# A four-layer decoder step with prompt and paged sample attention: per-head keys with query blocks in place of the latent form

### What does this kernel compute?

```python
def mem_attend(q, mk, mv):
    s = jnp.einsum('bthd,bmhd->bhtm', q, mk).astype(jnp.float32) * MEM_SCALE
    p = jax.nn.softmax(s, axis=-1).astype(mv.dtype)
    return jnp.einsum('bhtm,bmhd->bthd', p, mv).reshape(B, T, MEM_WIDTH)

def mla_attend(q_lat, q_rope, ckv, krope, qpos, kpos):
    s = (jnp.einsum('bthc,bsc->bhts', q_lat, ckv).astype(jnp.float32)
         + jnp.einsum('bthr,bsr->bhts', q_rope, krope).astype(jnp.float32)) * MLA_SCALE
    s = jnp.where((kpos[None, :] <= qpos[:, None])[None, None], s, -1e30)
    p = jax.nn.softmax(s, axis=-1).astype(ckv.dtype)
    return jnp.einsum('bhts,bsc->bthc', p, ckv)

def mla_mix(c_q, pos, ckv, krope, g_q, w_q_up, w_k_up, w_v_up):
    q = (rmsnorm(c_q, g_q) @ w_q_up).reshape(B, T, MLA_HEADS, QK_NOPE + QK_ROPE)   # 8 heads, 128 + 64
    q_rope = rope(q[..., QK_NOPE:], pos)
    q_lat = jnp.einsum('bthd,chd->bthc', q[..., :QK_NOPE], w_k_up)                 # latent of 256
    o_lat = ...  # mla_attend, in query blocks for the prompt
    return jnp.einsum('bthc,chd->bthd', o_lat, w_v_up).reshape(B, T, MLA_WIDTH)
...
        tok = mla_mix(...) if l >= N_A_LAYERS else pool_mix(...)
        mem_o = mem_attend(q_m.reshape(B, T, MEM_HEADS, MEM_HEAD_DIM), mem_k[l], mem_v[l])
        mixed = jnp.concatenate([tok * jax.nn.silu(gate_t), mem_o * jax.nn.silu(gate_m)], axis=-1)
        x = x + mixed @ w_out[l]
```

### Which lines change?

The kernel is written anew in most of its parts:

- Prompt attention: for each head the keys (128 rows) and values are made out of the latents, for all tokens so far (steps k and v, in prepare). Queries go in blocks of 128 on the partitions, against units of up to 512 keys: two score matmuls, a row maximum by VectorE from PSUM, the exponential with that maximum as bias and the row sum as a by-product, transposes of the probabilities (four of 128 x 128), a copy of them by ScalarE, the value product (four matmuls of 128 columns), and an accumulator in SBUF that VectorE rescales from unit to unit. The causal mask is added by one matmul. Scores are made two units ahead.
- Samples: one gather brings two pages (the cache is laid as pairs of pages in rows of 640); all four samples are worked together, each on 32 partitions, with products of 32 x 256; a running maximum again.
- Memory attention: queries on the partitions, a row maximum, and probabilities transposed.
- SiLU is made of Tanh on ScalarE and (1 + tanh) times z on VectorE, the factor 0.5 folded in elsewhere.
- Reciprocals of denominators are taken of one column, not of 128 x 512.
- x is loaded and y stored transposed; weights are laid so that a partition's part is one run; the memory projection is interleaved with the first half's A layers.
- PSUM: five rotating banks and three for scores.

```diff
-    def bank(marks=1):
-        return claim('ps', rot('bank', 3), marks)
-
-    def fixed(b, marks=1):
-        return claim('ps', b, marks)
+    def ring(buf, n, marks=1):
+        return claim(buf, rot(buf, n), marks)
+
+    def bank():
+        return claim('ps', rot('bank', 5))
+
+    def sbank():
+        return claim('pS', rot('sbank', 3))
...
+                pm = [ring('Pm', 2) for _ in range(2)]
+                for p in range(2):
+                    add('mS', hf=hf, l=l, h=h, c0=c0, p=p, qm=qm, ps=sbank(), pm=pm[p])
...
+        def product_of(i):
+            PT[i] = ring('PTs', 2)
+            add('pT', j=j, i=i, p=P[i], pt=PT[i], b7=bank())
+            yield
+            add('pV', j=j, i=i, pt=PT[i], pg=pg[i], o=bank())
+            if i + 2 < nb:
+                gather(i + 2)
+        for i in range(nb):
+            kr = ring('kTs', 2)
+            ct = []
+            for b in range(NSB):
+                c = ring('cTs', 4)
+                ct.append(c)
+                add('pC', j=j, i=i, b=b, pg=pg[i][b], c=c, b7=bank())
+                if b == 1:
+                    yield
+            add('pK', j=j, i=i, pg=pg[i], c=kr, b7=bank())
+            yield
+            if i:
+                yield from product_of(i - 1)
+            P[i] = ring('Ps', 2)
+            add('pS', j=j, i=i, ct=ct, kr=kr, ps=sbank(), p=P[i])
+        yield
+        yield from product_of(nb - 1)
...
-                    def score(i):
-                        pt[i] = claim('pT', rot('pT', 3))
-                        r = i - 4 * gtc
-                        add('S', hf=hf, j=j, h=h, c0=c0, i=i, r=r, cs=128 * max(r, 0), p=pt[i], ps=bank())
-                    score(0)
-                    for i in range(last + 1):
-                        if i + 1 <= last:
-                            score(i + 1)
-                        r = i - 4 * gtc
-                        add('V', hf=hf, j=j, h=h, c0=c0, i=i, cs=128 * max(r, 0), p=pt[i], acc=acc, first=i == 0, final=i == last)
-                        between(1 + (1 if i % 4 == 0 else 0))
-                    add('olat', hf=hf, j=j, h=h, c0=c0, w=w, acc=acc, ps=bank())
...
+        def prepare(h):
+            w = ring('wsl', 2)
+            add('hload', j=j, h=h, w=w)
+            H = heads[h] = dict(kT=ring('kT', 2), v=ring('v', 2), q=[], sg=[])
+            for ci in range(2):
+                c0 = ci * 512
+                qs = ring('q', 3)
+                H['q'].append(qs)
+                add('q', hf=hf, j=j, h=h, c0=c0, w=w, q=qs, ps=bank(), pr=bank())
+                yield
+                if ci == 0:
+                    for kc in range(nkt // 4):
+                        add('k', hf=hf, j=j, h=h, kc=kc, w=w, kT=H['kT'], ps=bank(), final=kc == nkt // 4 - 1)
+                        yield
+                    for kc in range(nkt // 4):
+                        add('v', hf=hf, j=j, h=h, kc=kc, w=w, v=H['v'], ps=bank(), final=kc == nkt // 4 - 1)
+                        yield
+                sg = ring('sgB', 3)
+                H['sg'].append(sg)
+                add('qg', hf=hf, j=j, h=h, c0=c0, w=w, sg=sg, ps=bank(), th=claim('th', 0))
+                yield
+            add('wdone', w=w)
+        units = []
+        for h in range(8):
+            for qb in range(8):
+                gq = hf * 8 + qb
+                nu = gq // 4 + 1
+                for u in range(nu):
+                    units.append(dict(h=h, qb=qb, u=u, nu=nu, t0=4 * u, nk=min(4, gq + 1 - 4 * u), hf=hf, j=j,
+                                      lastq=(u == nu - 1 and qb % 4 == 3), lasth=(u == nu - 1 and qb == 7)))
...
+        def score(i):
+            x = units[i]
+            H = heads[x['h']]
+            x['p'] = ring('P', 3)
+            x["st"] = ring("stat", 6)
+            x["pst"] = units[i - 1]["st"] if x["u"] else None
+            add('S', **x, ps=sbank(), q=H['q'][x['qb'] // 4], kT=H['kT'])
+        score(0)
+        score(1)
+
+        for i in range(len(units) + 2):
+            if i < len(units):
+                x = units[i]
+                if i + 2 < len(units):
+                    y = units[i + 2]
+                    if y['h'] not in heads or (y['qb'] == 0 and y['u'] == 0 and y['h'] > 0):
+                        drain(prep)
+                        prep = prepare(y['h'] + 1) if y['h'] < 7 else iter(())
+                        hold = 3
+                    score(i + 2)
+                x['pt'] = ring('PT', 2)
+                add('T', **x, b6=bank())
...
-    cache_d = din("cache", [CACHE_ROWS, 320])
+    cache_d = din("cache", [CACHE_ROWS // 2, 640])
...
+                diag = u['u'] == u['nu'] - 1
+                pe.matmul(bank(c)[:, 0:n], qn[:, q.s, qb * 128:(qb + 1) * 128], kT[:, kc_.s, k0:k0 + n], start=True, stop=False)
+                ins = pe.matmul(bank(c)[:, 0:n], qr[:, q.s, qb * 128:(qb + 1) * 128], krT[:, k0:k0 + n], start=False, stop=not diag)
+                if diag:
+                    ins = pe.matmul(bank(c)[:, n - 128:n], identb[:], ntri[:], start=False, stop=True)
+                keys = [fullkey(c)]
+                if u['lastq']:
+                    keys.append(freekey(q))
+                if u['lasth']:
+                    keys.append(freekey(kc_))
+                ins.then_inc(*mark('pe', *keys))
...
+                for t in range(nk):
+                    ins = pe.transpose(half(b6)[:, t * 128:(t + 1) * 128], P[:, p.s, t * 128:(t + 1) * 128], idT[u['j']][:])
+                ins.then_inc(*mark('pe', fullkey(b6), freekey(p)))
...
+                product(bank(o)[:, 0:128],
+                        [(PT[:, pt.s, t * 128:(t + 1) * 128], v_[:, vv.s, (t0 + t) * 128:(t0 + t + 1) * 128]) for t in range(nk)]
+                        ).then_inc(*mark('pe', *keys))
...
-            elif k == 'S':
...
-                product(bank(c)[:, cs:512], [(ckvT[:, 0, i * 128:(i + 1) * 128], qlT[:, 0, cs:512]),
-                                             (ckvT[:, 1, i * 128:(i + 1) * 128], qlT[:, 1, cs:512]),
-                                             (krT[:, i * 128:(i + 1) * 128], qrT[:, cs:512])]
-                        ).then_inc(*mark('pe_main', fullkey(c), ('S_pe', hf, j, h, c0)))
...
+                    for kk in range(2):
+                        ins = pe.transpose(half(b7)[:, (cc * 2 + kk) * 128:(cc * 2 + kk + 1) * 128], pgb[:, pg.s, kk * 384 + cc * 128:kk * 384 + (cc + 1) * 128], idP[u['j']][:])
+                ins.then_inc(*mark('pe_page', fullkey(b7)))
...
+                for b in range(NSB):
+                    ins = pe.transpose(half(b7)[:, b * 128:(b + 1) * 128], pgb[:, u['pg'][b].s, 256:384], identb[:])
+                ins.then_inc(*mark('pe_page', fullkey(b7)))
...
+                for cc in range(2):
+                    for b in range(NSB):
+                        w.wait_ge(*full(u['ct'][b]))
+                        ins = pe.matmul(bank(c)[b * 32:(b + 1) * 32, 0:256], QLs[:, cc, b, :], cTs[:, u['ct'][b].s, cc, :], start=(cc == 0), stop=False)
+                        if cc:
+                            ins.then_inc(*mark('pe_page', freekey(u['ct'][b])))
+                for kk in range(2):
+                    for b in range(NSB):
+                        ins = pe.matmul(bank(c)[b * 32:(b + 1) * 32, kk * 128:(kk + 1) * 128], QRs[:, kk, b, :], kTs[:, kr.s, b, :], start=False, stop=(kk == 1))
+                ins.then_inc(*mark('pe_page', fullkey(c), freekey(kr), ('qs_pe', u['j'])))
...
+                for kk in range(2):
+                    for b in range(NSB):
+                        ins = pe.matmul(bank(o)[b * 32:(b + 1) * 32, 0:256], PTs[:, pt.s, kk, b * 32:(b + 1) * 32], pgb[:, u['pg'][b].s, kk * 384:kk * 384 + 256],
+                                        start=(kk == 0), stop=(kk == 1))
+                ins.then_inc(*mark('pe_page', fullkey(o), freekey(pt), *[freekey(c) for c in u['pg']]))
...
+            act.activation(out=th[:, 0:n], in_=bank(c)[:, lo:lo + n], func=AF.Tanh, bias=0.0, scale=0.5
+                           ).then_inc(*mark('act', fullkey(dst), ('aend_act', hf) if l < 2 else ('bend_act', hf)))
...
+            return dve.scalar_tensor_tensor(out=dst, in0=th[:, 0:n], scalar=1.0, in1=bank(c)[:, lo:lo + n], op0=ALU.add, op1=ALU.mult)
...
+                act.activation(out=P[:, p.s, 0:n], in_=bank(c)[:, 0:n], func=AF.Exp, bias=stat[:, st.s, 1:2], scale=MLA_SCALE, accum_out=stat[:, st.s, 2:3]
+                               ).then_inc(*mark('act', freekey(c), fullkey(p), ('lu', st.s, st.n)))
+                if u['u']:
+                    act.activation(out=stat[:, st.s, 3:4], in_=stat[:, u['pst'].s, 1:2], func=AF.Exp, bias=stat[:, st.s, 1:2], scale=-1.0
+                                   ).then_inc(*mark('act', ('lu', st.s, st.n)))
...
+                dve.tensor_reduce(out=stat[:, s, 0:1], in_=bank(c)[:, 0:n], axis=AX.X, op=ALU.max, negate=True).then_inc(*mark('dve', ('nmx',) + key))
+                w.wait_ge(*at('nmx', *key))
+                if u['u']:
```

(122 more changed lines are left out.)

1831 lines of the change are left out of this document (952 added, 879 removed).

### What does the profiler show before the change?

The page is one execution under the profiler, slowest core; times in us unless marked ns, Lnnn a source line. Parts: engine busy times, 40 slices in busy tenths (PEclk is TensorE's granted clock), DMA queues, the critical chain, the costliest instruction groups (busy, mean ns, idle before and its releaser), DMA issues.

```text
span 5961.0 us, 59832 instructions; the slowest of 8 cores (5899.8 to 5961.0 us)
## 1 busy us (share of the span) xinstructions
PE 4112.8 (69%) x19610; PEld 1718.3 (29%) x19610; DVE 1718.4 (29%) x2811; ACT 1544.2 (26%) x3212; POOL 1335.7 (22%) x1495
## 2 busy tenths in 40 slices
PE   4666666666666556553777788888758777788885
PEld 2222222222223223221333333333323333333333
DVE  1444443333332443343221211111222221211112
ACT  1323223323331322311222222222123323222221
POOL 1000010101000001002333333443134333343430
PEclk7878777877777677775766766666768766766776
DMA  8232221122114204134332332333353233332333
GB/s 143 30 44 29 39 24 12 16 34 19 12 11 90 34 16 54 23 61 46 37 36 32 38 35 34 38 38 38 52 53 39 33 34 37 35 43 31 38 37 66
DMA packets 467927, 232.59 MB, mean 39 GB/s; under 512 B 211268, under 2 KB 455764, under 8 KB 467626
## 3 DMA queue, kind: packets, MB, share of 16 engines
q0 software_dynamic: 448576, 191.26, 28.4%
q1 hardware_dynamic: 19058, 37.50, 1.9%
HBM read 404.29 MB, written 15.90 MB: 70 GB/s over the span
## 4 chain that ended last, share of the span: by engine, by line
PE 56%; DVE 16%; DMA 9%; issue 9%; ACT 6%; POOL 3%; DVEq 0%; another core or an unknown queue 0%; SPq 0%; ACTq 0%; POOLq 0%
PE psF L715 36%; DVE s_rden L1383 4%; DMA s_pgb<-cache,s_idx 4%; PE psF L959 3%; PE psF L1001 3%; PE psB L978 3%; DVE s_rden L1506 3%; PE psB L979 3%; PE psF L961 2%; PE psF L960 2%; DMA s_wsl<-winb 2%; POOL s_pgb L704 2%; ACT L1197 1%; POOL s_wsl L651 1%; DVE s_olT L1511 1%
## 5 line engine op out<-in xcount | busy, mean ns | idle before, releaser
L704 POOL DMA_INDIRECT s_pgb<-cache,s_idx x1024 | 965.7, 943 | 1656.2 <-PE psF L1001 1406.0
L1522 DVE COPY s_ckvTs<-psB 128x512 bf16<-128x512 bf16 x512 | 217.3, 424 | 1658.7 <-PE psB L979 1425.8
L715 PE MATMUL psF<-s_hT,s_wsl 128*128 128x512 bf16 (+1 forms) x2160 | 454.5, 360 | 176.0 <-DVE s_hT L1302 59.6
L715 PE MATMUL psF<-s_qlT,s_ckvT 128*128 128x512 bf16 (+3 forms) x1280 | 423.3, 420 | 76.8 <-DVE s_mixT L1389 61.1
L1197 ACT ACTIVATE s_pT<-psF 128x512 bf16<-128x512 f32 (+3 forms) x640 | 333.5, 532 | 506.1 <-PE psF L715 471.5
L1205 ACT COPY s_krTs<-psB 64x256 bf16<-64x256 bf16 x512 | 186.9, 365 | 1046.3 <-PE psF L715 683.6
L959 PE MATMUL psF<-s_pT,s_cnat 128*128 128x512 bf16 (+3 forms) x640 | 283.1, 442 | 224.5 <-ACT s_pT L1197 116.4
L978 PE MATMUL psB<-s_identb,s_pgb 128*128 128x128 bf16 x2048 | 349.5, 264 | 118.6 <-DMA s_pgb<-cache,s_idx 82.6
L715 PE MATMUL psF<-s_hT,s_wmem 128*128 128x512 bf16 (+1 forms) x1280 | 341.9, 422 | 96.0 <-DVE s_mixT L1389 45.9
L715 PE MATMUL psF<-s_cqn,s_wsl 128*64 128x512 bf16 (+3 forms) x720 | 253.8, 506 | 169.6 <-DMA s_wsl<-winb 154.0
L715 PE MATMUL psF<-s_mixT,s_wsl 128*128 128x512 bf16 (+1 forms) x1920 | 354.7, 345 | 8.9 <-DMA s_wsl<-wout 8.9
(11 more groups left out here) (204 smaller groups left out, 5072.2 us busy)
## 6 DMA issues: line engine op xcount, KB each, us to landing
s_wsl<-wout POOLq DMA_DIRECT2D x32, 768.0 KB, 7.5
s_wsl<-wina POOLq DMA_DIRECT2D x32, 512.0 KB, 9.2
s_pgb<-cache,s_idx POOLq DMA_INDIRECT x1024
s_wsl<-winb POOLq DMA_DIRECT2D x48, 256.0 KB, 4.8
s_wmem<-wina POOLq DMA_DIRECT2D x32, 256.0 KB, 7.1
s_tokbuf<-x SPq DMA_DIRECT2D x16, 512.0 KB, 4.3
s_wmem<-winb POOLq DMA_DIRECT2D x32, 256.0 KB, 5.5
y<-s_tokbuf SPq DMA_DIRECT2D x16, 512.0 KB, 2.6
```

Source lines behind the costliest of these rows:

```text
L704: po.indirect_dma_start(out=pgb[:, c.s, 1:321], out_offset=None, in_=cache_d[:, :], in_offset=bass.IndirectOffsetOnAxis(idx[:, col:col + 1 ...
L715: ins = pe.matmul(out, a, b, start=(first and i == 0), stop=(final and i == len(pairs) - 1))
L1522: dve.tensor_copy(out=ckvTs[:, t.s * 2:t.s * 2 + 2, :, :], in_=psB[:, 0:512].rearrange("p (k c s) -> p k c s", c=2, s=128)).then_inc(*mark ...
```

### How long did it take before?

| | before |
|---|---|
| time, median of 3 runs | 6023.1 us (6014.24 to 6078.36) |
| the profiled execution, its time | 5962.06 us |
| span of its slowest core | 5961.0 us |
| TensorE busy (matmul) | 4112.8 us, 69%, 19610 matmuls |
| VectorE, ScalarE, GpSimd busy | 1718.4, 1544.2, 1335.7 us |
| chain that ended last | PE 56%, DVE 16%, DMA 9%, issue 9%, ACT 6% |
| granted TensorE clock, mean | 0.723 |
| DMA packets | 467927, of them 211268 under 512 B |

### What happened to the run time?

The kernel now needs 21.8% less time.

The changed kernel takes 4718.4 us (median of 4, 4685.88 to 4764.11) beside 6018.67 us; the ratio is 0.7821, 95% interval 0.7717 to 0.7924, so about 1,300 us are gone.

A forecast was written before the change was run, and what follows sets the result against it. The prediction took TensorE to bound the kernel where the change acts, busy 549 of 700 us in the second half's B layers. Terms of 1,400 us less 50 for stalls took 5,960 to about 4,600 us, range 4,100 to 5,100.

The forecast's parts named there:

- Reciprocals, 300 us for the prompt's latent: Prompt's normed latent: TensorE's 305.9 us of waits for VectorE's 3,353 ns reciprocal and two products vanish, 300 us off.
- another term: Memory heads' reciprocals, fewer table changes and weight loads in runs, charged together: 200 us off.
- Fewer table changes: ScalarE's table changes become fewer; no size of its own, within 200 us shared with memory heads' reciprocals and weight loads.
- Page work, 450 us: Page work on TensorE: value matmuls 150 us off, scores 200 off, rotary transposes 100 off.
- the value products: Page work's value matmuls, 257.8 us, go in four partition groups and overlap in part: 150 us off.
- the scores: Page work's 32-column scores, 230.8 us and about as much for the rotary part, become fewer and wider: 200 off.
- the rotary transposes: Page work: half of 1,024 rotary transposes go, priced like the kind taking 349.5 us for 2,048: 100 us off.
- Prompt attention, 250 us net: Score tiles: two of six TensorE passes go, 500 us; per-head keys, values and 128-column products give back about 250.
- off the path: Added VectorE work, some 1.2 us for each of 640 units, hides behind TensorE; 50 us charged for head-change stalls.
- the way to a slower kernel: In-order chain from scores to value product stalls TensorE 2.5 us in each of 640 units: about 6,200 us; slower, chance 0.04.
- The start, 200 us: Kernel start: the memory projection and input transposes, run alone before, are overlapped: 200 us off.

### Why was the prediction right, and where its steps were not?

The forecast was 4,600 us, 4,100 to 5,100, and 4,718 was measured. The direction, the size and the claim that TensorE's busy time and its waits for VectorE carry the gain held. But the sum came out by terms that missed on both sides, so that its closeness is in part luck.

The main cause of the measured outcome, by what removing it from the kernel before is worth, is the ScalarE and VectorE work that stood in TensorE's path: the 128 wide reciprocals of some 3,355 ns and the 282 table changes of 1,283 ns. With all pages, copies in place of these reciprocals and Tanh in place of Silu took 723 of the 1,280 us off; without the page work they took 795 of 858. By the profiles, some 470 us of the 723 are waits of TensorE that went, and 260 are the same matmuls done sooner at a higher granted clock (0.723 to 0.773), which may in part be due to the changed values of those runs. With the values as they are, putting Silu back into the changed kernel cost 277 us; the reciprocals were not put back, so their some 370 us stand only for the kernel before. The second cause is the new form of the work on TensorE, above all of the page work, which cost 1,316 us of the kernel before and costs 892 of the changed one, 424 less. Against the kernel with copies and Tanh the changed kernel keeps TensorE busy for 990 us less and lets it wait 444 us more, and takes 540 us less in all.

- Reciprocals, 300 us for the prompt's latent (with the memory heads' in another term): right in mechanism and a little small. Both together gave about 370, of which some 280 are waits and the rest the higher clock. The wait of 305.9 us that the term was read from shrank by 182 when only the division went.
- "Fewer table changes", one of three things in a term of 200 us: under-sized. The tables alone are 280 to 330. The prediction gave them no number of their own, and read of ScalarE only that it is busy 192 of 700 us; but a load stands between scores and probabilities, which TensorE's list waits for in order.
- Page work, 450 us: about right in the end, by two errors. TensorE's page work fell by 809 us: 201 for the value products (150 charged), 336 for the scores (200), 219 for the rotary transposes (100; they were priced like the other transposes, but the 1,024 of them held TensorE for 287.3 us), and 53 net for the other transposes, which had no term. And the waits for gathers, which the sum left out, rose from 83 to 454 us; with all gathers but the first two rounds' left out the changed kernel is 558 us faster. The failed step is that a term of TensorE time was taken for a term of the span, with no look at the transfer that feeds it.
- Prompt attention, 250 us net for two passes fewer less the short products: TensorE's own time fell more, from 1,913 us to 1,474 with queries, keys and values counted in. One full pass with its narrow forms was 290 us, not 260 (220.0 + 30.0 + 22.2 + 17.6). On the span it came to little: without pages, wide reciprocals and table changes, all of the rest is worth 63 us.
- The running maximum, "off the path" and charged 50 us: this failed. Left out, the changed kernel is 305 us faster. The prediction compared VectorE's 1.2 us for a unit of work (128 queries against up to 512 keys) with TensorE's time for a unit, a comparison of rates; but reduction, negated maximum, exponential, transpose, copy and value product follow one another, and the exponential waited 1,076 us in all (732.0 + 344.0) for the scaled maximum. The forecast named this chain only as the way to a slower kernel, at 2.5 us a unit; it is 305 / 640 = 0.48 us a unit.
- The start, 200 us for the overlapped memory projection and the input transposes: failed. The first half's latents came 40 us earlier (790 to 750 us). TensorE was busy 455 of 790 us before and 436 of 750 now: the overlap moved work, and did not fill the idle part.
- The granted clock, 0.723 before and 0.770 after, had no term in the sum. It rose in every kernel here that was made shorter, and what it is worth in the changed one is not separated.

So 723 us (reciprocals, tables, and the clock that came with them) and 424 us (pages) make 1,147 of some 1,280. The remaining 130 are form of attention, loads and stores together; without the page work it is 63, so that part of it belongs to how the pieces act together. I can show of it only that the maximum takes 305 us back; the new loads and stores, the layout of the weights and the PSUM banks were not tried alone. What the 809 us of page work would have given with gathers that never wait is not measured as such, since the kernel before has gather waits too.

The table changes also agree with the Trainium skill, ScalarE: Activation LUTs, What ACT_TABLE_LOAD costs, in the load itself: it says about 1,283 ns, and all 319 loads of the run with Silu put back have that mean. It adds a drain of about 1,380 ns, 2.66 us in all. By that figure of the page, 302 more loads are an estimated 803 us, while 277 us were measured in the time, so most of such a switch was hidden there.

### What carries over to other kernels?

Count, before any matmul, the instructions of one engine that stand in the chain another waits for in order: a wide reciprocal or a table change between two TensorE steps can cost most of its length although its engine is idle some three quarters of the time (here 277 us for 387 us of loads, and 370 us for 341 us of reciprocals). Functions that share a table (here Exp and Tanh: 17 loads where Exp and Silu had 299), and denominators of one column per row, are cheap ways out. Compare two kernels by busy and idle time of the limiting engine, and not by busy time alone: here both sides' idle times were alike only because new waits took the place of old ones. When TensorE work that is fed by gathers is made shorter, the lead of the gathers has to grow with it: measure the time from the buffer's release to the transfer's landing (here 6.4 us of a round of 13.9). Gathers laid down a full round ahead of their use should hide it; no run here tried that.

### What was not expected of the hardware?

Matmuls with 32 columns of weights overlap far more when they go to four partition groups in turn: 1,024 of 256 columns with a mean of 303 ns had TensorE busy for 57.1 us, less than a fifth of their sum, where the same number with a mean of 344 ns, two in a row for one sample, had it busy for 257.8 us before. The granted clock of the kernel before rose from 0.723 to 0.754 with the same matmuls when Silu was replaced by Tanh; since the values changed as well, whether data or the missing loads raised it stays open. With Silu put back into the changed kernel and the same values it fell from 0.770 to 0.759 on the slowest core, so at most a small part lies with the loads there. And the clock was higher, 0.85 to 0.79, in the first half's B layers, where TensorE was busier in share than before (552 of 780 us, and 730 of 1,110).
